# Scan of a hybrid layer: the sums of log-decays by fp32r matmuls on two parts instead of one fp32 matmul

### What does this kernel compute?

```python
def ssd_scan(x, dt, a_log, b_in, c_in, init_state):
    A = -jnp.exp(a_log.astype(f32))                     # 32 heads, 8 groups of 4
    a_cs = jnp.cumsum((dtf * A).reshape(bsz, nc, CHUNK, h), axis=2)
    seg = a_cs[:, :, :, None, :] - a_cs[:, :, None, :, :]
    decay_in = jnp.exp(jnp.where(lower, seg, -jnp.inf))
    scores = jnp.einsum('bclhn,bcshn->bclsh', Ch, Bh)
    y_diag = jnp.einsum('bclsh,bcshp->bclhp', scores * decay_in, xdt)
    ...
    y = (y_diag + y_off).reshape(bsz, t, h, p)
# once forward, once backward in time, and then
y = y_f + fl(y_b) + lp['d_skip'][:, None] * xs
y = rmsnorm(y * silu(z)) @ w_ssd_out
```

### What does the change do?

The decays dtA are split once, at the head of the stage, into a part rounded to fp32r (dAh, by ScalarE) and the rest (by VectorE, in place), and the two masks are copied as fp32r. POOL then makes four products for a step instead of two, into one buffer instead of two, and TensorE runs four fp32r matmuls instead of two fp32 ones. The exponential goes straight into the buffer of M, and `finish` works in place in xd. In POOL's slot, rT and xd now come behind the carry and A.

```diff
-    rT = [sb(f"s_rT{i}", [P, 2, HPG, P]) for i in range(2)]
-    E = sb("s_E", [P, HPG, P])
+    rT = sb("s_rT", [P, 2, 2, HPG, P], F32R)
+    dAh = sb("s_dAh", [P, NT, 64], F32R)
+    gtr, ltr = sb("s_gtr", [P, P], F32R), sb("s_ltr", [P, P], F32R)
-    yb = sb("s_yb", [P, XW])
...
             def build_rT(b):
                 g, c = b // NT, b % NT
-                if b >= 2:
-                    pool.wait_ge(T_mm, b - 1)
+                if b:
+                    pool.wait_ge(T_mm, b)
                 for d, tri in ((0, K.tri_le), (1, K.tri_ge)):
                     at = 4 * g + d * HEADS
-                    ins = nc.gpsimd.tensor_tensor(rT[b % 2][:, d], per_head(K.dtA[:, c, at:at + HPG], P),
-                                                  tri[:, :].unsqueeze(1).to_broadcast([P, HPG, P]), ALU.mult)
+                    for r, part in ((0, dAh[:, c, at:at + HPG].bitcast(F32)), (1, K.dtA[:, c, at:at + HPG])):
+                        ins = nc.gpsimd.tensor_tensor(rT[:, d, r], per_head(part, P),
+                                                      tri[:, :].unsqueeze(1).to_broadcast([P, HPG, P]), ALU.mult)
                 ins.then_inc(rT_done, 1)
...
             for q in range(SLOTQ):
                 a, b, f = ssd_steps(q)
-                if q >= NT - 1 and q - NT + 1 < STEPS:
-                    build_rT(q - NT + 1)
-                if b is not None:
-                    skip(b)
                 g, k = (q - 2) // NT, (q - 2) % NT
                 if 0 <= g < GROUPS:
                     carry(g, k)
...
                 if b is not None:
                     forward_part(b)
+                if q >= NT - 1 and q - NT + 1 < STEPS:
+                    build_rT(q - NT + 1)
+                if b is not None:
+                    skip(b)
...
-                nc.tensor.matmul(ps_T[:, :, :], K.tri_gt[:, :], rT[b % 2][:, 0], start=True, stop=False)
-                nc.tensor.matmul(ps_T[:, :, :], K.tri_lt[:, :], rT[b % 2][:, 1], start=False, stop=True).then_inc(T_mm, 1)
+                if b == 0:
+                    pe.wait_ge(masks_r, 2)
+                for d, mask in enumerate((gtr, ltr)):
+                    for r in range(2):
+                        mm = nc.tensor.matmul(ps_T[:, :, :], mask[:, :], rT[:, d, r], start=d == 0 and r == 0, stop=d == 1 and r == 1)
+                mm.then_inc(T_mm, 1)
...
             def exps(b):
                 act.wait_ge(T_mm, b + 1)
-                if b:
-                    act.wait_ge(M_done, b)
-                nc.scalar.activation(E[:, :, :], ps_T[:, :, :], ACT.Exp).then_inc(E_done, 1)
+                if b >= 2:
+                    act.wait_ge(y_mm, b - 1)
+                nc.scalar.activation(M[b % 2][:, :, :], ps_T[:, :, :], ACT.Exp).then_inc(E_done, 1)
...
-                nc.vector.tensor_tensor(M[b % 2][:, :, :], B[:, :, :], E[:, :, :], ALU.mult).then_inc(M_done, 1)
+                nc.vector.tensor_tensor(M[b % 2][:, :, :], B[:, :, :], M[b % 2][:, :, :], ALU.mult).then_inc(M_done, 1)
...
-                y = yb
+                y = xd[f % 2]
```

More of the change, by code:

```diff
@@ L966, in phase_ssd @@
     pv = [sb(f"s_pv{i}", [P, 4, 2, XW]) for i in range(2)]
-    rT = [sb(f"s_rT{i}", [P, 2, HPG, P]) for i in range(2)]
-    E = sb("s_E", [P, HPG, P])
+    rT = sb("s_rT", [P, 2, 2, HPG, P], F32R)
+    dAh = sb("s_dAh", [P, NT, 64], F32R)
+    gtr, ltr = sb("s_gtr", [P, P], F32R), sb("s_ltr", [P, P], F32R)
+    dA_hi, dA_lo, masks_r = sem("s_dA_hi"), sem("s_dA_lo"), sem("s_masks_r")
     stl = sb("s_stl", [P, P]); stu = sb("s_stu", [P, P])
@@ L1089, in _ @@
             pool.wait_ge(par_in, 16)
+            pool.wait_ge(dA_hi, 1)
+            pool.wait_ge(dA_lo, 1)
             def build_rT(b):
                 g, c = b // NT, b % NT
-                if b >= 2:
-                    pool.wait_ge(T_mm, b - 1)
+                if b:
+                    pool.wait_ge(T_mm, b)
                 for d, tri in ((0, K.tri_le), (1, K.tri_ge)):
                     at = 4 * g + d * HEADS
-                    ins = nc.gpsimd.tensor_tensor(rT[b % 2][:, d], per_head(K.dtA[:, c, at:at + HPG], P),
-                                                  tri[:, :].unsqueeze(1).to_broadcast([P, HPG, P]), ALU.mult)
+                    for r, part in ((0, dAh[:, c, at:at + HPG].bitcast(F32)), (1, K.dtA[:, c, at:at + HPG])):
+                        ins = nc.gpsimd.tensor_tensor(rT[:, d, r], per_head(part, P),
+                                                      tri[:, :].unsqueeze(1).to_broadcast([P, HPG, P]), ALU.mult)
                 ins.then_inc(rT_done, 1)
@@ L1244, in _ @@
         def _(act):
+            nc.scalar.activation(dAh[:, :, :], K.dtA[:, :, :], ACT.Copy).then_inc(dA_hi, 1)
+            nc.scalar.activation(gtr[:, :], K.tri_gt[:, :], ACT.Copy).then_inc(masks_r, 1)
+            nc.scalar.activation(ltr[:, :], K.tri_lt[:, :], ACT.Copy).then_inc(masks_r, 1)
             def token_major(a):
@@ L1317, in _ @@
         def _(dve):
+            dve.wait_ge(dA_hi, 1)
+            nc.vector.tensor_tensor(K.dtA[:, :, :], K.dtA[:, :, :], dAh[:, :, :].bitcast(F32), ALU.subtract).then_inc(dA_lo, 1)
             def weighted(a):
@@ L1346, in mix @@
                 dve.wait_ge(E_done, b + 1)
-                if b >= 2:
-                    dve.wait_ge(y_mm, b - 1)
-                nc.vector.tensor_tensor(M[b % 2][:, :, :], B[:, :, :], E[:, :, :], ALU.mult).then_inc(M_done, 1)
+                nc.vector.tensor_tensor(M[b % 2][:, :, :], B[:, :, :], M[b % 2][:, :, :], ALU.mult).then_inc(M_done, 1)
             def finish(f):
```

### What does the profiler show before the change?

One profiled execution on the slowest core, in us unless ns is written; L12 is line 12 of the kernel. 1 busy time (PEld: TensorE's weight loads), 2 busy tenths in 40 slices (PEclk: granted clock), 3 DMA queues, 4 the chain that ended last, 5 costly groups with the idle time before them and its releaser, 6 DMA issues. The chain is left out here.

```text
span 3025.6 us, 40625 instructions
## 1 busy us (share of the span) xinstructions
PE 2618.1 (87%) x15117; PEld 2280.5 (75%) x15117; DVE 2236.7 (74%) x3784; ACT 1046.5 (35%) x1515; POOL 697.2 (23%) x582
## 2 busy tenths in 40 slices
PE   4979999998899999598785238799999999999995
PEld 3967777777777777398685238698999999898984
DVE  2556666662476677523479999599999999999997
ACT  3224444442243333221332138333333333333332
POOL 0000000000365566100000038232323232323230
PEclk7989999999899999799897669899999999999997
DMA  6421112112323222332211005899999999999994
GB/s 253 169 103 46 60 46 77 53 52 102 124 72 121 72 87 78 134 150 91 105 42 42 14 41 238 346 410 410 399 404 397 403 398 403 398 401 400 400 402 193
DMA packets 147402, 615.36 MB, mean 203 GB/s; under 512 B 13104, under 2 KB 72272, under 8 KB 84432
## 3 DMA queue, kind: packets, MB, share of 16 engines
q1 hardware_dynamic: 110128, 345.26, 30.5%
q0 software_dynamic: 36864, 268.45, 21.6%
q10 hardware_dynamic: 288, 0.03, 0.0%
HBM read 557.29 MB, written 56.41 MB: 203 GB/s over the span
## 5 line engine op out<-in xcount | busy, mean ns | idle before, releaser
L2076 POOL DMA_INDIRECT p_uv<-in_uv_rows,merged x256 | 331.0, 1293 | 736.3 <-DVE merged L2228 660.6
L2090 PE MATMUL p_pa<-h2D,w_hi 128*128 128x384 f32 x1024 | 345.7, 338 | 9.5 <-PEq L2309 8.8
L2092 PE MATMUL p_pa<-h2D,w_lo 128*128 128x384 f32 x1024 | 345.3, 337 | 0.0
L2091 PE MATMUL p_pa<-h2D,w_hi 128*128 128x384 f32 x1024 | 345.1, 337 | 0.0
L2228 DVE SCALAR_TENSOR_TENSOR merged<-p_uv,p_sw,merged 128x1024 f32<-128x1024 f32 x256 | 328.9, 1285 | 9.2
L2127 ACT ACTIVATE w_hi<-w_raw 128x2048 fp32r<-128x2048 f32 x126 | 241.5, 1917 | 267.2 <-PE p_py L2106 246.8
L2214 DVE CUSTOM_DVE_ANT_0 p_uv<-p_uv,merged 128x1024 f32<-128x1024 f32 x256 | 307.3, 1219 | 14.7 <-DMA p_uv<-in_uv_rows,merged 14.7
L2104 PE MATMUL p_py<-w_hi,p_wh 128*128 128x512 f32 x768 | 303.9, 396 | 6.7 <-DVE w_lo L2192 6.7
L2192 DVE TENSOR_TENSOR w_lo<-w_raw,w_hi 128x2048 fp32r<-128x2048 f32 x126 | 288.5, 2289 | 27.8 <-ACT w_hi L2127 27.7
L105 DVE TENSOR_TENSOR w_lo<-w_raw,w_hi 128x2048 fp32r<-128x2048 f32 x64 | 150.7, 2356 | 208.4 <-ACT w_hi L100 208.2
L2105 PE MATMUL p_py<-w_lo,p_wh 128*128 128x512 f32 x768 | 303.5, 395 | 0.0
(11 more groups left out here) (351 smaller groups left out, 5972.5 us busy)
## 6 DMA issues: line engine op xcount, KB each, us to landing
w_raw<-in_w_stream SPq DMA_DIRECT2D x190, 1024.0 KB
g_dram<-e_st SPq DMA_DIRECT2D x6, 4096.0 KB, 11.3
p_g<-g_dram SPq DMA_DIRECT2D x64, 384.0 KB
t_ada<-in_w_ada SPq DMA_DIRECT2D x16, 1024.0 KB, 10.1
xc_dram<-c_xc SPq DMA_DIRECT2D x8, 1284.0 KB, 4.5
s_xx<-xc_dram SPq DMA_DIRECT2D x8, 642.0 KB, 6.0
s_bc<-xc_dram SPq DMA_DIRECT2D x8, 642.0 KB, 8.0
gate_dram<-s_gst SPq DMA_DIRECT2D x16, 320.0 KB, 5.2
```

The source lines that it names most:

```text
L2076: nc.gpsimd.indirect_dma_start(uv[:, k % RING, :], None, K.uv_rows, bass.IndirectOffsetOnAxis(K.sidx[:, t, c:c + 1], 0)).then_inc(K.gather ...
L2090: nc.tensor.matmul(ps_a[m][:, :], wh[:, k, cols], K.h2D[0][:, k, :], start=k == 0, stop=False)
L2091: nc.tensor.matmul(ps_a[m][:, :], wh[:, k, cols], K.h2D[1][:, k, :], start=False, stop=False)
L2092: mm = nc.tensor.matmul(ps_a[m][:, :], wl[:, k, cols], K.h2D[0][:, k, :], start=False, stop=k == KD - 1)
```

### How fast was the old version?

| | |
|---|---|
| time, median of 3 runs | 3030.18 us (3029.78 to 3034.5) |
| the profiled execution, its time / its span | 3027.34 us / 3025.6 us |
| matmuls into s_pT: first and last start | 804.2 and 1232.0 us |
| 1100 to 1200 us: busy PE, DVE, ACT, POOL | 96.47, 74.30, 39.70, 59.59 us, granted clock 1.00 |
| 1000 to 1200 us: VectorE idle until POOL had made A | 22.9 us, 18 times |
| the same: VectorE idle until s_py was there (at L1360) | 19.2 us, 8 times |
| the same: POOL idle until ScalarE's squares (before xd) | 56.3 us, 16 times |
| VectorE's add A to B, L1344, mean there / last one of the stage | 1444 ns / 0.69 us |
| VectorE's product into M, L1349, mean there / near the end of the stage | 1412 ns / 0.69 us |
| w_lo, L105, there | 7 of mean 2474 ns |
| one `finish` and masking (L1360 to L1334) | 1157.37 to 1160.82 us |
| steps 37, 38 and 39: start of A | 1213.73, 1223.74 and 1232.14 us |

### Faster or slower?

Slower: a run takes 0.53% more time than it did.

The changed kernel takes 3047.54 us (median of 5 runs, 3046.57 to 3049.11) against 3030.18 us: a ratio of 1.0053, 95% interval 1.0039 to 1.0067. It is slower by 17 us. The profiled execution has a span of 3045.9 us, 20.3 us more than before.

The account below looks back on a forecast made before the run. The prediction took TensorE to bound the scan stage; its 32 us saving would turn into waits for VectorE, the mean slot staying about 10.9 us, with 3 us added at the stage's end: about 3032 us, range 3008 to 3049.

Parts of the forecast that it names:

- TensorE sets the pace before the change: Scan stage before the change: TensorE is the bound, busy 96.47 us of 100, with a step of about 10.9 us.
- TensorE's saving of 0.8 us a step: Scan stage: four fp32r matmuls for two fp32 ones save about 0.8 us a step, 32 us over 40 steps.
- A loop of 10.4 us through A, four products, skip term and finish: Scan step: POOL's chain of 7.0 us, finish, masking and hand-overs make 10.4 us, where TensorE would need 10.1.
- The new order as a burden: POOL's slot: the skip term, before made ahead of A, comes behind four products; VectorE's finish needs it, closing a loop.
- A step with a w_lo grows by 1 us: Scan stage: 1 us more in each of 16 slots, VectorE's list growing from about 11.5 us to about 12.5.
- The mean slot stays about 10.9 us: Scan stage: the mean slot stays about 10.9 us, and TensorE's saving turns into waits for VectorE.
- The stage's end, 3 us: End of the scan stage, where A came every 8.4 to 10 us: the loop adds about 1 us a step, 3 us.
- The forecast's case on the slow side: Scan stage: every w_lo slot grows by 2 us instead of 1, giving 3048 us; chance of slower 0.40.

### Why was the prediction right, and where its sum was too small?

The main cause: POOL's two added products a step cost about 35 us, more than all the rest of the change gained. With these two left out and everything else of the change kept, the kernel took 3012.42 us, against 3047.54 with them and 3031.09 for the kernel before the change, in the runs made beside this one. Over half of the 35 us comes from VectorE and POOL taking turns in one place. VectorE's operations with two SBUF inputs and POOL's hold each other up, so an operation that makes the scan's weighted inputs (xs, 128x256) took 1186 ns on the mean instead of 529, and a pair of them beside the products 2.43 us instead of 0.75 beside none. With the one operand taken from PSUM instead of SBUF, under the same four products, it took 409 ns, and the kernel 3028.34 us, 19 us less.

The Trainium skill, "SBUF — State Buffer", section "Who interferes with whom", states that a VectorE instruction with at most one SBUF input, outside the two-port modes, does not contend with GpSimd. By that rule the trace agrees: the same 128x256 product took 409 ns with its input in PSUM and 1186 ns with it in SBUF.

Where the time went, as the mean from the start of one step's A to the next (A is POOL's operation on the masked scores). Steps in which VectorE also makes the low part of a weight unit (w_lo, 128x2048) stand apart:

| kernel | 15 steps with a w_lo | 24 without |
|---|---|---|
| before | 10.82 us | 11.04 us |
| before, with the new order of POOL's slot | 11.45 | 10.24 |
| the change with two products instead of four | 11.29 | 9.92 |
| the change | 12.39 | 10.66 |

The two added products cost 1.10 us in a step with a w_lo and 0.74 in one without, 34 us in all. The new order costs 0.63 in the one and gives back 0.80 in the other.

The points of the prediction, one by one:

- *TensorE sets the pace before the change.* Only in part. With the same fp32 matmuls, and TensorE still busy 96.25 of the 100 us from 1100 us on, the new order of POOL's slot alone brought the kernel from 3031.09 to 3025.08 us.
- *TensorE's saving of 0.8 us a step, 32 us in all.* Nearly right: four fp32r matmuls hold TensorE 1.01 us where two fp32 ones held it 1.72, which is 0.7 us a step and 28 in all. That little of it reaches the end was right too: with the fp32 matmuls put back under four products the kernel took 3052.45 us, so the saving was worth 5 us there.
- *A loop of 10.4 us through A, four products, skip term and finish.* Right in size: most of the steps of the third and fourth chunk without a w_lo took 10.41 to 10.45 us. But it is not the only thing that holds them: with the skip term made right behind A, so that it no longer closes the loop, the quickest of these steps still took 10.03 us, now by VectorE's own list, and the whole kernel gained 5 us.
- *The new order as a burden.* Only half seen. The order of POOL's slot alone, with two products, made the kernel faster, because POOL no longer stood 103 us in the stage waiting for ScalarE's squares ahead of the skip term. The prediction saw the loop that the order closes, and not the wait that it takes away.
- *A step with a w_lo grows by 1 us, from about 11.5 to 12.5, because xs and w_lo now run beside POOL's products, skip term and carry.* The mechanism and the 12.5 were right (12.39 on the mean; VectorE was busy 10.63 us of it, 9.15 before). The start was not: before the change these steps took 10.82 us, so VectorE's list in them cannot have been 11.5. They grew by 1.57 us, 24 us over 15 intervals, where the prediction had 16 in 16.
- *The mean slot stays about 10.9 us.* This is the step that failed, and it does not follow from the prediction's own terms: 16 slots of 12.5 us and 24 of 10.4 have a mean of 11.24, which over 40 slots is 14 us more than 10.9. Even with shorter steps in the first chunk of a group, 10.9 would need 9.8 us in each of the 24. The measured mean interval went from 10.95 to 11.33 us: the 24 steps without a w_lo gave back 0.38 us each, 9 us together, and this does not cover 24.
- *The stage's end, 3 us.* The last three intervals took 27.4 us before (from 1204.74 to 1232.14) and 31.7 after (1218.83 to 1250.5), 4.3 us more.

So the mechanism was right, with TensorE's saving turned into waits for VectorE, and the direction leaned the right way. The centre of 3032 us was 15 us low by a sum that left its own terms; added up as they stand, they come to about 3047. That 3047.54 us lies within 3008 to 3049, by 1.5 us, is owed to the width of the range. The forecast's case on the slow side, every slot with a w_lo growing by 2 us, named 3048 us; that it fits is partly luck, since they grew by 1.57 and the rest came from elsewhere. In the profiles, the 36 intervals ahead of the last three grew by 10.4 us in all (399.8 to 410.1), where nothing was forecast, and the last three by 1.3 us more than forecast.

What stays open: of the 35 us, taking xs off the contended path gave back 19 and moving the skip term 5. A kernel with both was not run, so how much the two together return, and what the rest of the 35 is, is not shown. With xs read from PSUM VectorE still waited for the skip term: 1.89 us in a step without a w_lo, and 1.56 in one with it, where POOL's fourth product had stood 3.08 us beside w_lo.

### What carries over to other kernels?

When work is moved from TensorE to POOL, price it on VectorE too: here each xs beside POOL's products took 0.66 us longer on the mean than before, and the added products cost more than the matmuls saved. A stage in which TensorE is busy 96% may still be held up in part by another engine's order; here moving a few lines of POOL's list was worth 6 us. Take each kind of step from the intervals of the trace before, not from a single slot, and then add up the terms that were written down, by number of steps, before a mean is named. And where an operand is in PSUM as well as in SBUF, reading it from PSUM takes the operation out of the contention; here that was one operand of one line.

### What did the runs show of the hardware?

- The contention goes both ways and goes by who came first: w_lo, started 0.27 us ahead, made a POOL product of 1.04 us take 3.08; a carry of 0.61 us took 2.65 beside another w_lo, whose 2.70 us were 2.28 in the free. Where two streams of such operations interleave, both look longer in the profile while neither is idle: the add 1.45 us instead of 0.69, a product 1.49 instead of 1.04, an xs 1186 ns instead of some 400.
- A VectorE operation with one input in PSUM and one in SBUF kept its time beside POOL's operations: 0.41 us for 128x256 and 0.69 for 128x512, and xs with one input in PSUM took 409 ns beside four products.
- Four fp32r matmuls of 512 columns held TensorE 1.01 us, 0.25 us each; one fp32 matmul of that size, which the trace shows as two entries, held it 0.86 us.
- The mean granted clock from 1100 to 1200 us was 1.00 before and 0.93 after, where TensorE was busy 96.47 and 87.07 us: more waits in the stage came with a lower clock too. The clock does not explain the times: in the same window it was 0.95 with the fp32 matmuls put back (3052.45 us) and 0.96 with two products (3012.42 us), and from 900 to 1000 us it was 0.91 with xs read from PSUM (3028.34 us) and 0.94 in the changed kernel (3047.54 us).
